# Normed tiles 4 to 15 of the first sequence: transposed by DMA instead of by TensorE and VectorE

### What is the reference?

```python
h = rmsnorm(x, norm_mix_g)
proj = h @ w_in                       # q, k, v of 12 heads; u of the SSM; two gates
# three groups of 4 heads: windows (128, 512, 2048) with dilations (1, 4, 16)
for g in groups: o_g, lse_g = dilated_group_attention(rope(q), rope(k), v)
attn = sum(softmax(lse) * o_g)
ssm  = s5_branch(u)                   # diagonal complex SSM, then a GLU
x = x + (sigmoid(gate0) * (attn @ w_attn_out) + sigmoid(gate1) * ssm) @ w_out
h2 = rmsnorm(x, norm_ffn_g)
x = x + (silu(h2 @ w_gate) * (h2 @ w_up)) @ w_down
out = rmsnorm(x, norm_final_g)
```

### What was edited?

Tiles 0 to 3 of the first sequence stay as they are. For tiles 4 to 15 TensorE's transposes and VectorE's copies are gone, and the queue issues a transposing DMA: tiles 4, 5 and 6 behind the loads of x tiles 8, 9 and 10, and tile ix + 7 in step ix of its list, between the store of the attention result and the next load of x. A tile's buffer in `htm` is free once its transfer has landed, and the projections wait for the landing.

```diff
         def dve_a(e, n):
             p = n % 2
             e.wait_ge(sg["a_root"], n + 1)
-            if n >= 18:
-                e.wait_ge(sg[f"aT{p}_in"], 16 * ((n - 18) // 2 + 1))
+            if n >= FIRST_TURNED + 2:
+                e.wait_ge(sg[f"aT{p}_in"], 16 * turn_no(n - 2))
             elif n >= 2:
                 e.wait_ge(sg["a_tr"], n - 1)
...
+        FIRST_TURNED = 4
+
+        def turn_no(n):
+            return (n - FIRST_TURNED) // 2 + 1
+
         def sp_a_turn(e, n):
 
             e.wait_ge(sg["a_normed"], n + 1)
-            e.wait_ge(sg["d_g1"], 8 * ((n - 16) // 4 + 1))
+            if n >= 16:
+                e.wait_ge(sg["d_g1"], 8 * ((n - 16) // 4 + 1))
             tt = n % 16
             e.dma_start_transpose(out=H3[:, :, tt * 128:(tt + 1) * 128], in_=htm[n % 2][:]).then_inc(sg[f"aT{n % 2}_in"], 16)
 
         def wait_h(e, q, ix):
 
-            if q == 0:
-                e.wait_ge(sg["a_evac"], min(ix + 1, 16))
-            else:
-                for p in range(2):
-                    if min(ix, 15) >= p:
-                        e.wait_ge(sg[f"aT{p}_in"], 16 * ((min(ix, 15) - p) // 2 + 1))
+            n = 16 * q + min(ix, 15)
+            e.wait_ge(sg["a_evac"], min(n + 1, FIRST_TURNED))
+            for m in (n - 1, n):
+                if m >= max(FIRST_TURNED, 16 * q):
+                    e.wait_ge(sg[f"aT{m % 2}_in"], 16 * turn_no(m))
...
                     transp(ix + 1)
-                if q == 0 and ix + 4 < 16:
-                    pe_a(e, ix + 4)
...
                 if q == 0:
-                    if ix + 4 < 16:
-                        dve_a_evac(e, ix + 4)
                     if ix + 5 < 16:
                         dve_a(e, ix + 5)
...
                 for t in range(6, 11):
                     sp_a(e, t)
+                    if t >= 8:
+                        sp_a_turn(e, t - 4)
...
                 if q == 0:
+                    if ix + 7 < 16:
+                        sp_a_turn(e, ix + 7)
                     if ix + 11 < 16:
                         sp_a(e, ix + 11)
```

### What does the profiler show before the change?

One profiled execution on the slowest core, in us unless ns is written; L12 is line 12 of the kernel. 1 busy time (PEld: TensorE's weight loads), 2 busy tenths in 40 slices (PEclk: granted clock), 3 DMA queues, 4 the chain that ended last, 5 costly groups with the idle time before them and its releaser, 6 DMA issues.

```text
span 2062.8 us, 36452 instructions; the slowest of 8 cores (2050.6 to 2062.8 us)
## 1 busy us (share of the span) xinstructions
PE 1932.6 (94%) x11496; PEld 1006.8 (49%) x11496; DVE 935.7 (45%) x1965; ACT 827.9 (40%) x1694; POOL 390.6 (19%) x689
## 2 busy tenths in 40 slices
PE   4789898899998998879999999999999999999998
PEld 2545576444445676644444444444444444444443
DVE  6675678545554457754464222222323232322312
ACT  4655567534455656742253132323223232323211
POOL 6646766200003246620000200000000000000000
PEclk9979999999999999999999999999999999999999
DMA  7635368764344324674235993130303122131201
GB/s 184 162 95 136 111 204 212 150 173 132 93 129 118 106 73 148 169 152 147 73 101 123 193 165 113 31 113 11 111 22 93 51 69 75 36 108 31 92 1 62
DMA packets 128376, 225.32 MB, mean 109 GB/s; under 512 B 60352, under 2 KB 84544, under 8 KB 124096
## 3 DMA queue, kind: packets, MB, share of 16 engines
q1 hardware_dynamic: 118912, 176.32, 27.4%
q0 software_dynamic: 9280, 46.66, 13.3%
HBM read 202.27 MB, written 56.85 MB: 126 GB/s over the span
## 4 chain that ended last, share of the span: by engine, by line
PE 77%; DVE 5%; issue 5%; ACT 5%; POOL 4%; DMA 3%; SPq 1%; DVEq 0%; ACTq 0%; POOLq 0%
PE bank L1749 15%; PE bank L1756 15%; PE bank L1786 14%; PE bank L1371 9%; PE bank L1510 4%; PE bank L848 4%; PE bank L648 3%; PE bank L1488 2%; PE bank L1481 2%; PE bank L861 2%; PE bank L1474 1%; PE bank L908 1%; DMA xst<-x 1%; DVE bank L1121 1%; DMA att<-ob 1%
## 5 line engine op out<-in xcount | busy, mean ns | idle before, releaser
L1749 PE MATMUL bank<-h2fm,wgu 128*128 128x512 bf16 x1408 | 332.7, 380 | 0.0
L1756 PE MATMUL bank<-h2fm,wgu 128*128 128x512 bf16 x1408 | 332.7, 379 | 0.0
L1727 DVE TENSOR_TENSOR actb<-silu,bank 128x512 bf16<-128x512 f32 x176 | 121.0, 688 | 424.8 <-PE bank L1756 412.3
L1786 PE MATMUL bank<-wd,actb 128*128 128x512 bf16 x1342 | 291.0, 380 | 0.5 <-DVE xr L1707 0.5
L1691 ACT ACTIVATE silu<-bank 128x512 f32<-128x512 f32 x176 | 105.1, 597 | 407.2 <-PE bank L1749 407.0
L1371 PE MATMUL bank<-h_fm,dpw 128*128 128x512 bf16 x1024 | 235.8, 383 | 3.0 <-ACT sA L1524 2.4
L1756 PEld LDWEIGHTS bank<-h2fm,wgu 128*128 128x128 bf16 x1408 | 137.8, 98 | 166.1
L1749 PEld LDWEIGHTS bank<-h2fm,wgu 128*128 128x128 bf16 x1408 | 137.8, 98 | 166.1
L1786 PEld LDWEIGHTS bank<-wd,actb 128*128 128x128 bf16 x1342 | 131.2, 98 | 159.2 <-issue 1.0
L848 PE MATMUL bank<-wg,h_fm 128*128 128x512 bf16 x768 | 189.3, 391 | 2.1 <-ACT qktm L1008 1.0
L1027 ACT ACTIVATE prob<-bank,ob 128x256 bf16<-128x256 f32 (+1 forms) x384 | 136.9, 426 | 121.3 <-DVE ob L1121 79.2
(11 more groups left out here) (192 smaller groups left out, 2639.0 us busy)
## 6 DMA issues: line engine op xcount, KB each, us to landing
xst<-x SPq DMA_DIRECT2D x32, 512.0 KB, 7.1
xres<-x SPq DMA_DIRECT2D x32, 512.0 KB, 5.4
x1buf<-xres SPq DMA_DIRECT2D x32, 512.0 KB, 3.8
xf<-x1buf SPq DMA_DIRECT2D x32, 512.0 KB, 4.5
xr<-x1buf SPq DMA_DIRECT2D x32, 512.0 KB, 3.7
out<-xr SPq DMA_DIRECT2D x32, 512.0 KB, 2.9
dpw<-wdp POOLq DMA_DIRECT2D x8, 1664.0 KB, 14.3
maty<-ssm_mats SPq DMA_DIRECT2D x16, 768.0 KB, 6.0
```

Source lines behind the costliest of these rows:

```text
L1727: e.tensor_tensor(out=AC3[:, c, :], in0=silu[m % 2][:], in1=banks[2 + m % 2][:, :], op=ALU.mult).then_inc(sg["f_act"], 1)
L1749: ins = e.matmul(banks[m % 2][:, :], lhsT=W[:, kc, cs], rhs=H2[:, kc, :], start=kc == 0, stop=kc == 7)
L1756: ins = e.matmul(banks[2 + m % 2][:, :], lhsT=W[:, 8 + kc, cs], rhs=H2[:, kc, :], start=kc == 0, stop=kc == 7)
L1786: ins = e.matmul(bF[k % 3][:, :], lhsT=AC3[:, c, i * 128:(i + 1) * 128], rhs=WDF[c][:, half * 512:(half + 1) * 512], start=c == 0, stop=c ...
```

### How fast was the old version?

| | before |
|---|---|
| two timed runs | 2065.85 and 2383.03 us |
| the profiled execution's own time | 2064.33 us |
| its span (slowest core; all cores) | 2062.8 us (2050.6 to 2062.8) |
| granted TensorE clock, mean of a core | 0.985 to 0.989 |
| busy: TensorE, VectorE, ScalarE, GpSimd | 94%, 45%, 40%, 19% |
| 84.75 to 95.27 us (two steps of the loop): TensorE busy, ScalarE busy | 10.52 us, 8.83 us |
| 90 to 107 us: TensorE busy, granted clock, DMA share | 7.16 us, 0.81, 0.98 |
| 107 to 140 us: TensorE busy, granted clock, DMA share | 27.65 us, 0.76, 0.28 |
| longest wait of VectorE's maxima (L1127) for DMA att<-ob, 20 to 115 us | 12.5 us |

### What was predicted before the run?

Prediction: TensorE is full where first-attention-phase steps run undisturbed, and the DMA engines bind from 90 to 107 us. Terms -3 + 6 + 2 gave 5 us more than 2064, so 2069 us, range 2053 to 2092.

### What happened to the run time?

The kernel needs nearly the same time, 0.41% more.

The changed kernel takes 2073.3 us against 2064.6 us before: the ratio is 1.0041 with a 95% interval of 1.0030 to 1.0053, so it is slower by 0.41%, 8.7 us. (The medians here leave out runs in which the cores of one die ran at a lower clock.) The profiled execution took 2075.39 us. The forecast was 2069 us.

The account below looks back on a forecast made before the run.

Parts of the forecast that it names:

- work saved: First attention phase: at most 7.2 us of TensorE transposes saved, about five tiles' worth, 2 to 3 us, likely left.
- late tiles: Tiles 9 to 12, turned between 70 and 110 us: one or two delays outside the existing stall, 5 to 8 us.
- late stores: Stores that queue behind the turned tiles in the same queue: about 2 us slower.
- the stall near 90 us: From 90 to 107 us DMA engines bind; VectorE's maxima wait 12.5 us for a store of attention results.
- The strongest way to a slower kernel: Tiles 9 to 14 land 15 us or more after issue, holding up VectorE's norming; clock drops again: about 2110 us.
- The clock: The clock may stay low somewhat longer; no size given, left to the range.

### Why the prediction missed the size: a term was left out

**Outcome and cause.** The change made the kernel 8.7 us slower (0.41%; 1.0030 to 1.0053). It has two causes, of like size. First, tiles transposed by DMA while a bulk load of another queue is in flight land late and hold up the stores behind them: the changed kernel with the number of waits ahead of a projection put back to the old one is still slower than the kernel before by 1.0023 (1.0013 to 1.0032), about 5 us. Second, the new bookkeeping puts more wait instructions ahead of the projections, 138 at 51 ns on TensorE, which is busy for 94% of the span: put alone into the old kernel, a like number (147) costs 1.0027 (1.0014 to 1.0040). Taking the 138 out of the changed kernel gave 3.4 us back (2073.3 to 2070.0 us). That the waits cost time is shown; by what path they do is not.

**Direction: right, size: too small.** The forecast was 5 us slower, from -3 (work saved), +6 (late tiles) and +2 (late stores). The step that failed is the sum itself, which had no term for the added waits; they measured 3.4 us taken out and 1.0027 put in alone. The diff showed them: the function that waits for the normed tiles went from one or two waits to three, and it is called 98 times. The 5 us stand close to what the landings did (4.0 us at block 16, where the last turned tile has been used; about 5 us in the whole kernel with few waits), but partly by luck: as the next paragraphs show, a gain that wasn't seen and delays that were put too high offset each other. The Trainium skill, page Perfetto Trace Analysis, section Identifying Dependency Chains, says that instructions that wait on several engines may have EventSemaphore instructions inserted ahead of them; the traces agree, with 2,814 of them on TensorE's sequencer against 2,700.

**The saved work: no gain seen, 2 to 3 us forecast.** The prediction took the value of the transposes that fall away from two steps in which TensorE was full, and counted it for about five tiles, those after the stall near 90 us; for the earlier ones it expected nothing. For the earlier ones that is what came, and the stall isn't the only reason: TensorE wasn't full there. These are two stretches ahead of the stall in the kernel before (length, then busy us and count of TensorE, its weight loads, VectorE, ScalarE and GpSimd, then granted clock, DMA share, GB/s):

```profile
40.00:60.00 20.00, 13.47 (x111) 8.43 (x112) 17.83 (x26) 9.86 (x27) 19.18 (x20) 0.83 0.27 79
60.00:80.00 20.00, 16.66 (x165) 10.79 (x163) 17.23 (x26) 12.79 (x35) 19.28 (x23) 1.00 0.52 130
```

TensorE is idle for 6.5 and 3.3 of 20 us there, and GpSimd, which makes the SSM tables, is busy for 19.2 and 19.3. With tiles 4 to 8 turned, block 9 starts within 0.2 us of where it did, in the change and with only those and tiles 13 to 15 turned. For the later tiles the gain can't be told from the delays in the same stretch: from block 12 to block 16 the distance of the changed kernel to the old one falls by 0.3 us only (+4.3 to +4.0). There TensorE was busy for 27.65 of 33 us in the kernel before (107 to 140 us), so not full either.

**Late tiles: right in kind.** The prediction had landings of about 15 us for tiles 9 to 12, an issue 10.5 us ahead of the projection, and so one or two delays of some 5 us. In the trace one tile took 18.6 us, and projections waited three times, 14.4 us in all, once for 12.2; that tile went out at 85.65 us, only 6.7 us before its projection was ready for it. Most of that fell into the stall that was there already, as was allowed for. But not the whole stretch is alike: the tile issued at 77.3 us, with the tables' stores in flight, took 6.7 us, and the one issued after the 1.5 MB load had begun took 18.6. With the load moved to 106 us, the tile issued at 111 us took 17.2 us, and the distance between the two kernels at block 16 grew from 4.0 to 9.0 us. The transfers themselves are small. In the quiet stretch from 458 to 494 us of the kernel before, three tiles' worth of packets (3,072 of 256 bytes among them) took 9.7% of 36 us:

```profile
DMA packets 3170, 0.82 MB, mean 23 GB/s; under 512 B 3168, under 2 KB 3168, under 8 KB 3168
## 3 DMA queue, kind: packets, MB, share of 16 engines
q1 hardware_dynamic: 3168, 0.79, 9.7%
```

That is 1.2 us of all 16 engines for a tile of 256 KB; averaged over the twelve tiles of the first sequence the queue took 2.85 us more per tile. The Trainium skill, page DMA: Bandwidth & Descriptors, section Latency and other measured facts, gives 261 GB/s for a transposing DMA with a non-contiguous middle dimension; from that page a tile would be an estimated 1.0 us, near the 1.2 us of the quiet stretch.

**Late stores: right in kind, small.** The stores of attention results went out some 15 us later than before (102.2 instead of 87.8 us), since the queue works in order and one tile's issue and the load behind it took 6.3 and 6.6 us. They landed 3.6 and 7.5 us later than before (109.5 and 117.7 instead of 105.9 and 110.2 us), and VectorE waited 18.5 us for stores between 80 and 125 us, where it had waited 13.6. The prediction's 2 us were for this; only the net of all landings, 4.0 us at block 16, could be measured.

**The strongest way to a slower kernel didn't come.** The prediction had named 2110 us, by three pairs of late tiles at 12 us each that hold up the norming. Only one tile was that late in the changed kernel, since only one was issued close behind the bulk load, and the norming of the next tiles was not what waited.

**The clock was left to the range.** The prediction said that TensorE's clock might stay low somewhat longer and gave it no term. In the profiled executions TensorE spent 55.5 us at the lower level of its clock (1.2 GHz, mean of the cores) before, 69.5 with the change, 64.4 with the change and the old number of waits, and 60.1 in the old kernel with added waits; the mean granted clock of the timed runs was 0.9863, 0.9838, 0.9842 and 0.9855. So a part of both causes reaches the time through the clock, or goes along with it. Which of the two it is was not tested.

**Open.** Part of the loss shows up in the projection phase after the first attention phase, where neither tiles of the first sequence are turned nor waits were added: 257.6 us before, 259.9 with the change, 258.0 with few waits, 259.0 in the old kernel with more waits, with 256.9 to 264.2 from core to core in the change. It goes with the added waits, but how they act on this phase was not shown; the three cores of the change that were slowest there (262.7 to 264.2 us) had 7 to 10 us at the lower clock in it, four of the other five 3.4 us. Nor was it shown why 98 of the 147 waits put into the old kernel, those of the first sequence, cost nothing up to the end of its attention phase, so the 51 ns of a wait are no price for one. Nor was it tried to turn tiles without the added waits outside of the bulk loads, or to turn them from another engine's queue.

### What carries over to other kernels?

Count the wait instructions that a change puts into the stream of the engine that bounds the kernel, as you count its work: here three waits for one or two, 98 times, cost about as much as the whole scheduling effect of the change, and the added ones were satisfied by the order of the work already. Try it by putting them alone into the old kernel: their count times their length did not say where the time went. Price work that is taken off an engine in each stretch where it falls away, not in the one stretch where the engine is full. And before small transfers go onto a queue that also carries the stores others wait for, look at what bulk loads other queues have in flight at that time: moving one such load from 83 to 100 us was worth 8.7 us to the old kernel and made the changed one trail it by 14.8 us.

### What did the runs show of the hardware that was not expected?

The time that SyncE's queue spends on the issue of a transposing DMA is not fixed: 1.2 us where nothing else is in flight, 3.0 to 3.8 us while large stores of the same queue are, and 6.3 to 8.9 us for one tile or two in each run while a load of 1 to 2.5 MB from GpSimd's queue is. The landing took 2.7 us at best and at most 7.8 us without such a load. Beside one it took 8.8 to 18.6 us in most cases, but not always: the tile issued at 122.22 us in the changed kernel, beside the 1 MB load of 117.77 us, took 1.76 us to issue and landed after 6.7. A wait whose semaphore has long reached its value still has 51 ns in TensorE's sequencer in every trace, and 147 of them, 7.5 us of sequencer time, made the old kernel slower by a ratio of 1.0027 (1.0014 to 1.0040); none of that showed up to block 47, behind 98 of them.
